# Reordered fill work around differential attention: adaLN columns from sums, a ring of four chunks, own keys through ScalarE

### What does this kernel compute?

```python
mod = silu(c) @ w_ada + b_ada                     # (B, 6D)
sh1, sc1, g1, sh2, sc2, g2 = split(mod, 6)
h = x * (1 + sc1) + sh1
q, k, v_a, z = split(h @ w_in, [512, 1024, 1536]) # z is 1024 wide
# 4 heads, two softmax maps each over 64 channels, causal
a = (softmax(q1 k1^T / 8) - lam * softmax(q2 k2^T / 8)) v_a
a = rms_norm(a, subln_g) * (1 - 0.2)
u, vs = split(gelu(z), 2)                         # spatial gating in chunks of 128
g_out = u * (tril(w_spatial) @ layer_norm(vs) + b_spatial)
x = layer_norm(ALPHA * x + (1 + g1) * (concat(a, g_out) @ w_out))
h = x * (1 + sc2) + sh2
f = (silu(h @ w_gate) * (h @ w_up)) @ w_down      # 2816 wide
x = layer_norm(ALPHA * x + (1 + g2) * f)
```

### What was edited?

- For shift and scale, `mt` multiplies the unsummed 128 rows of `acc` with a column of ones, eight times, so that `mf` and the copied row go; `mf` remains for the two gates that need a row.
- The ring of key and value chunks has four buffers instead of three, and its first three loads are issued before the second slot's projections.
- The own block's keys (`k` with t = 0) are evacuated by ScalarE instead of VectorE.
- The gating groups `s` of the former slot stand between the query groups, not between the own value groups; the next slot's `x` steps stand between the own value groups, not between the query groups.
- The queries' load stands right behind their store (or behind the second batch of the former slot, if that is later), not three batches before use.
- The transposes `t` of the next slot stand between the parts of the last two down groups, no longer ahead of them.
- A PSUM bank is taken in the order of last use among those that no group is open in, so that a transpose can run while a down group is open.
- At the start: lambda and the spatial weights are prepared behind the first slot's projections; the small loads and the first loads of `w_in` are issued at other places.

```diff
--- before.py
+++ after.py
@@ -91,8 +91,8 @@
 
 
 def mod_steps(i):
-    return ([("mc", i, kc) for kc in range(8)] + [("mb", i), ("mf", i, 0), ("mf", i, 1)]
-            + ([("mt", i)] if PARTS[i] not in (2, 5) else []))
+    return ([("mc", i, kc) for kc in range(8)] + [("mb", i)]
+            + ([("mf", i, 0), ("mf", i, 1)] if PARTS[i] in (2, 5) else [("mt", i)]))
 
 
 def z_tail(j):
@@ -108,22 +108,22 @@
 def kvz(j, tail):
 
     zn1, zn2, sg = tail
-    out = x_steps(j, 1, 0, 8) + x_steps(j, 0, 0, 8) if j == 0 else []
+    out = x_steps(j, 1, 0, 8) if j == 0 else []
     for h in range(4):
-        out += two("k", j, 1, h) + (x_steps(j, 0, 2 * h, 2 * h + 2) if j > 0 else [])
+        out += two("k", j, 1, h) + x_steps(j, 0, 2 * h, 2 * h + 2)
     out += [("kst", j, 1)]
     for h in range(4):
         out += two("k", j, 0, h) + zn1[h:h + 1]
-    out += [("kst", j, 0)] + ([("lam",), ("ws",), ("lam2",)] if j == 0 else [])
+    out += [("kst", j, 0)]
     for tb in range(4):
         out += two("v", j, 1, tb) + zn2[tb:tb + 1]
     out += [("vst", j, 1)]
     for tb in range(4):
-        out += two("v", j, 0, tb) + sg[tb:tb + 1]
-    out += sg[4:] + [("vst", j, 0)]
+        out += two("v", j, 0, tb) + (x_steps(j + 1, 1, 2 * tb, 2 * tb + 2) if j + 1 < NSLOT else [])
+    out += [("vst", j, 0)]
     for h in range(4):
-        out += two("q", j, h) + (x_steps(j + 1, 1, 2 * h, 2 * h + 2) if j + 1 < NSLOT else [])
-    out += [("qst", j)]
+        out += sg[h:h + 1] + two("q", j, h)
+    out += sg[4:] + [("qst", j)]
     return out + [("zv", j, tb) for tb in range(4)] + [("zu", j, g) for g in range(4)]
 
 
@@ -136,6 +136,15 @@
 
 def stage_t(j):
     return [("t", j, kc) for kc in range(8)]
+
+
+def down_and_t(j):
+
+    t, d = stage_t(j + 1), down(j, 6) + down(j, 7)
+    out = []
+    for k in range(6):
+        out += [t[k], d[k]]
+    return out + t[6:]
 
 
 def stage_gu(j):
@@ -170,7 +179,7 @@
             out += [("ml", j + 2)]
         if 1 <= g < 5:
             out += [("ln1b", j + 1, g - 1)]
-    return out + stage_t(j + 1) + down(j, 6) + down(j, 7)
+    return out + down_and_t(j)
 
 
 def attention(n0, n1):
@@ -186,8 +195,6 @@
     for n in range(n0, n1):
         j, h, half, i, pairs, en, first, last = BATCHES[n]
         out.append([("u", n)] + ends.get(n, []))
-        if j + 1 < NSLOT and n == FIRST[j + 1] - 3:
-            out[-1].append(("ql", j + 1))
         if last:
             out[-1].append(("ep1", j, h, half))
     return out
@@ -230,7 +237,7 @@
         order += mod_steps(i)
     none = ([], [], [])
     order += kvz(0, none)
-    order += [("ql", 0)]
+    order += [("ql", 0), ("ring",), ("lam",), ("ws",), ("lam2",)]
     first = kvz(1, z_tail(0))
     casts = [("cast", n) for n in range(20)]
     cut = first.index(("vst", 1, 1)) + 1
@@ -245,8 +252,9 @@
     order += weave(attention(6, 148), rest + [("tr1",)])
     zn1, zn2, sg = z_tail(NSLOT - 1)
     a0 = stage_a(0)
-    fill = zn1 + [("pad",)] * 6 + zn2 + a0[:10] + sg[:2] + a0[10:] + sg[2:] + [("ml", 1)]
-    fill += [("pad",), ("ln1b", 0, 0), ("ln1b", 0, 1), ("pad",), ("ln1b", 0, 2), ("ln1b", 0, 3), ("pad",)] + stage_t(0) + [("tr2",)]
+    fill = zn1 + [("pad",)] * 6 + zn2 + a0 + [("ml", 1)] + sg[:2]
+    fill += [("pad",), ("ln1b", 0, 0), ("ln1b", 0, 1)] + sg[2:4] + [("pad",), ("ln1b", 0, 2), ("ln1b", 0, 3)] + sg[4:] + [("pad",)]
+    fill += stage_t(0) + [("tr2",)]
     for j in range(NSLOT - 1):
         fill += stage_gu(j)
         if j + 1 < NSLOT - 1:
@@ -256,15 +264,19 @@
     d = [down(last - 1, g) for g in range(8)]
     order += [("tail",)] + d[0] + [("epb", last, 3, 1), ("epc", last, 3, 1), ("epd", last, 3, 1)] + d[1]
     order += [("ep2", last, 3, 1), ("fin", last, 3), ("mst", last, 3), ("ml", last)] + d[2] + d[3] + stage_a(last) + d[4]
-    order += [("ln1b", last, 0), ("ln1b", last, 1)] + d[5] + [("ln1b", last, 2), ("ln1b", last, 3)] + stage_t(last)
-    order += d[6] + d[7] + stage_gu(last)
+    order += [("ln1b", last, 0), ("ln1b", last, 1)] + d[5] + [("ln1b", last, 2), ("ln1b", last, 3)]
+    order += down_and_t(last - 1) + stage_gu(last)
     for g in range(8):
         order += down(last, g)
         if g >= 4:
             order += [("ln2a", last, g - 4)]
         if g >= 5:
             order += [("ln2b", last, g - 5), ("yst", last, g - 5)]
-    return order + [("ln2b", last, 3), ("yst", last, 3)]
+    order += [("ln2b", last, 3), ("yst", last, 3)]
+    for j in range(1, NSLOT):
+
+        order.insert(max(order.index(("qst", j)), order.index(("u", FIRST[j - 1] + 2))) + 1, ("ql", j))
+    return order
 
 
 def group_key(step):
@@ -279,32 +291,40 @@
     return None, False, False
 
 
+def by_act(key):
+    return key[0] in EVAC_ACT or (key[0] == "t" and key[2] % 2 == 1) or (key[0] == "k" and key[2] == 0)
+
+
 def group_tables(order):
 
 
     number, bank, evac, before = {}, {}, {}, {}
     count = {"a": 0, "d": 0}
-    holder = {}
+    holder, open_ = {}, set()
     few, many = [6, 7], [6, 7, 0, 1, 2, 3, 4, 5]
-    rot, turn = many, 0
+    rot = list(many)
     for step in order:
         if step[0] == "att":
-            rot, turn = few, 0
+            rot = list(few)
         if step[0] == "tail":
-            rot, turn = many, 0
+            rot = list(many)
             for b in range(6):
                 holder.pop(b, None)
         key, begins, ends = group_key(step)
         if key is None:
             continue
         if begins:
-            bank[key] = rot[turn % len(rot)]
-            turn += 1
-            before[key] = holder.get(bank[key])
-            holder[bank[key]] = key
+            b = [x for x in rot if x not in open_][0]
+            rot.remove(b)
+            rot.append(b)
+            bank[key] = b
+            open_.add(b)
+            before[key] = holder.get(b)
+            holder[b] = key
         if ends:
+            open_.discard(bank[key])
             number[key] = len(number) + 1
-            by = "a" if (key[0] in EVAC_ACT or (key[0] == "t" and key[2] % 2 == 1)) else "d"
+            by = "a" if by_act(key) else "d"
             count[by] += 1
             evac[key] = (by, count[by])
     return number, bank, evac, before
@@ -373,7 +393,7 @@
     TILES, TILE_END = weight_tiles(ORDER)
     TPOS = {t: i for i, t in enumerate(TILES)}
     NW = 6
-    NR = 3
+    NR = 4
     NB_ = len(BATCHES)
 
     with ExitStack() as st:
@@ -426,10 +446,9 @@
         uT = f32(127104, 2048).rearrange("p (g n) -> p g n", g=4)
         goT = b16(135296, 2048).rearrange("p (g n) -> p g n", g=4)
         acc = f32(139392, 1024)
-        modrow = f32(143488, 1024)
         wst = [f32(114816 + 8192 * i, 2048) for i in range(2)]
-        lamt = f32(131200, 256)
-        wspt = f32(132224, 512).rearrange("p (g s) -> p g s", g=4)
+        lamt = f32(135296, 256)
+        wspt = f32(136320, 512).rearrange("p (g s) -> p g s", g=4)
 
         x1 = [[f32(49152 + 16384 * s + 4096 * tb, 1024) for tb in range(4)] for s in range(2)]
         L1G, L1B, L2G, L2B = [f32(81920 + 4096 * i, 1024) for i in range(4)]
@@ -579,12 +598,11 @@
                     q = 8 * step[1] + step[2]
                     if q < 12 or 16 <= q < 44:
                         chunk_load(q + 4)
-                    if q in (6, 9):
-                        wi_load((q - 6) // 3)
-                    if q == 12:
+                    if q in (8, 10):
+                        wi_load((q - 8) // 2)
+                    if q == 11:
                         for kc in range(8):
                             x_load(0, kc)
-                        small_loads()
                         wi_load(2)
                         wi_load(3)
                     if step[2] == 0 and step[1] > 0:
@@ -596,6 +614,7 @@
                     if tau + 1 < 16:
                         x_load(tau + 1, kc)
                     if tau == 0 and kc == 7:
+                        small_loads()
                         for s in range(4, 10):
                             wi_load(s)
                         for q in range(16, 20):
@@ -762,9 +781,9 @@
                     for g in range(4):
                         ins = e.transpose(out=bk[:, g * 128:(g + 1) * 128], in_=wspt[:, g, :], identity=ident[:, :])
                 elif kind == "mt":
-                    evacuated(e, ("mf", step[1], 1))
+                    e.wait_ge(mod_acc, step[1] + 1)
                     for kc in range(8):
-                        ins = e.matmul(out=bk[:, kc:kc + 1], lhsT=modrow[0:1, kc * 128:(kc + 1) * 128], rhs=ones_t[0:1, 0:1],
+                        ins = e.matmul(out=bk[:, kc:kc + 1], lhsT=acc[:, kc * 128:(kc + 1) * 128], rhs=ones_t[:, 0:1],
                                        start=(kc == 0), stop=True, skip_group_check=True)
                 elif kind == "k":
                     j, t, h, half = step[1:]
@@ -905,17 +924,24 @@
                     e.wait_ge(lam_sum, 1)
                     e.activation(out=lsum[:, 2:4], in_=lsum[:, 0:2], func=AF.Exp).then_inc(lam_exp, 1)
```

(32 more changed lines are left out.)

### What did one profiled run look like?

One profiled execution on the slowest core, in us unless ns is written; L12 is line 12 of the kernel. 1 busy time (PEld: TensorE's weight loads), 2 busy tenths in 40 slices (PEclk: granted clock), 3 DMA queues, 4 the chain that ended last, 5 costly groups with the idle time before them and its releaser, 6 DMA issues.

```text
span 2725.5 us, 57187 instructions; the slowest of 8 cores (2700.8 to 2725.5 us)
## 1 busy us (share of the span) xinstructions
PE 2453.3 (90%) x20700; PEld 1363.9 (50%) x20700; DVE 1321.1 (48%) x2673; ACT 1316.0 (48%) x1454; POOL 522.0 (19%) x392
## 2 busy tenths in 40 slices
PE   2877898889888699999999999999989999999896
PEld 1334454445455355555555555555545555555443
DVE  4266584665655533544444444443434344344564
ACT  0323445455455366555556555555555555565010
POOL 0021120220221212005002300500230050014044
PEclk9898899999999899999999999999999999999998
DMA  8956777758534735445635644564454436355352
GB/s 217 270 133 170 167 173 184 209 161 209 160 112 142 246 127 164 160 150 164 213 134 163 216 169 140 166 212 145 153 187 163 168 118 224 123 185 183 122 186 85
DMA packets 179928, 461.79 MB, mean 169 GB/s; under 512 B 17478, under 2 KB 55110, under 8 KB 159948
## 3 DMA queue, kind: packets, MB, share of 16 engines
q1 hardware_dynamic: 103052, 303.44, 33.8%
q10 hardware_dynamic: 73728, 135.30, 16.5%
q0 software_dynamic: 2880, 19.40, 4.7%
HBM read 431.20 MB, written 65.67 MB: 182 GB/s over the span
## 4 chain that ended last, share of the span: by engine, by line
PE 73%; DVE 8%; DMA 8%; issue 4%; ACT 3%; SPq 2%; POOL 1%; ACTq 1%; DVEq 0%; POOLq 0%
PE pst L843 21%; PE pst L725 17%; PE pst L854 10%; PE pst L707 10%; PE pst L824 3%; DMA Kr<-KTs 2%; PE pst L776 2%; PE pst L783 2%; PE pst L804 2%; PE pst L790 2%; PE pst L797 2%; ACT PT L899 2%; DMA R<-w_in 1%; DMA QT<-Qs 1%; PE pst L831 1%
## 5 line engine op out<-in xcount | busy, mean ns | idle before, releaser
L899 ACT ACTIVATE PT<-pst 128x1024 bf16<-128x1024 f32 x992 | 961.0, 1022 | 713.0 <-PE pst L707 711.3
L843 PE MATMUL pst<-R 128*128 128x512 bf16 x2816 | 653.4, 381 | 15.7 <-DVE R L1176 10.3
L725 PE MATMUL pst<-Vr,PT 128*128 128x129 bf16 x8832 | 616.1, 223 | 10.8 <-DMA Vr<-Vs 8.2
L725 PEld LDWEIGHTS pst<-Vr,PT 128*128 128x128 bf16 x8832 | 515.0, 99 | 136.5 <-issue 136.3
L707 PE MATMUL pst<-QT,Kr 64*128 64x256 bf16 x4480 | 367.7, 277 | 52.4 <-DMA QT<-Qs 20.7
L843 PEld LDWEIGHTS pst<-R 128*128 128x128 bf16 x2816 | 265.3, 98 | 297.4 <-issue 27.0
L854 PE MATMUL pst<-R 128*128 128x512 bf16 x1408 | 321.8, 379 | 3.3 <-DVE R L1176 2.4
L707 PEld LDWEIGHTS pst<-QT,Kr 64*128 64x128 bf16 x4480 | 169.4, 95 | 297.1 <-issue 274.8
L1168 DVE SCALAR_TENSOR_TENSOR R<-R,pst 128x512 f32<-128x512 f32 x176 | 120.8, 686 | 323.6 <-ACT R L953 322.9
L1236 POOL TENSOR_TENSOR small<-small 128x2 f32<-128x2 f32 x64 | 47.4, 741 | 1059.7 <-DVE small L1112 1059.7
L953 ACT ACTIVATE R<-pst 128x512 f32<-128x512 f32 x176 | 105.1, 597 | 240.5 <-PE pst L843 232.9
(11 more groups left out here) (108 smaller groups left out, 2077.3 us busy)
## 6 DMA issues: line engine op xcount, KB each, us to landing
Vr<-Vs ACTq DMA_DIRECT2D x256, 260.0 KB, 4.8
Kr<-KTs ACTq DMA_DIRECT2D x256, 256.0 KB, 4.3
R<-wg_b SPq DMA_DIRECT2D x40, 1024.0 KB, 6.4
R<-wu_b SPq DMA_DIRECT2D x40, 1024.0 KB, 7.2
R<-xT SPq DMA_DIRECT2D x128, 256.0 KB, 10.8
R<-wd_b SPq DMA_DIRECT2D x32, 1024.0 KB, 6.7
R<-w_ada SPq DMA_DIRECT2D x48, 512.0 KB, 7.0
R<-wo_b SPq DMA_DIRECT2D x16, 1024.0 KB, 6.9
```

The costliest lines, as they stand in the source:

```text
L725: ins = e.matmul(out=Oacc(m, tb), lhsT=PT[n % 2][:, pair, m, t, tb * 128:(tb + 1) * 128], rhs=Vr[r][:, (i + 2 * pair + t) % 8, 0:129], sta ...
L843: ins = e.matmul(out=bk, lhsT=tile_of(wk, j, fg)[:, kc, fl * 128:(fl + 1) * 128], rhs=hT2[:, kc, :], start=(kc == 0), stop=(kc == 7))
L899: e.activation(out=dst, in_=src, func=AF.Exp, scale=0.125).then_inc(p_rdy, 1)
```

### How fast was the old version?

| what | before |
| --- | --- |
| time, median of 3 runs | 2738.06 us (2730.11 to 2777.83) |
| profiled execution, its own time | 2727.05 us |
| its span, slowest core (core 5) | 2725.5 us |
| spans of the eight cores | 2700.8 to 2725.5 us |
| PE busy | 2453.3 us, 90% |
| PE weight loads busy | 1363.9 us, 50% |
| DVE (VectorE) busy | 1321.1 us, 48% |
| ACT (ScalarE) busy | 1316.0 us, 48% |
| POOL (GpSimd) busy | 522.0 us, 19% |
| busy share of the 16 DMA engines at 100 to 130 us | 0.98 |
| PE busy in 0 to 34, 34 to 68, 68 to 100, 100 to 130 us | 6.92, 12.09, 25.86, 23.04 us |
| PE busy in 300 to 600, 600 to 900, 900 to 1100 us | 265.44, 262.02, 177.05 us |
| PE busy in 1400 to 1700, 1700 to 2000, 2000 to 2300 us | 293.08, 289.57, 281.63 us |
| PE busy in 2600 to 2725 us | 103.94 us |

### Did it help?

Change in run time: -2.7%.

| what | before | after |
| --- | --- | --- |
| time, median | 2738.06 us | 2663.51 us |
| ratio after to before | | 0.9734, 95% interval 0.9712 to 0.9755 |
| profiled execution, its own time | 2727.05 us | 2662.7 us |
| span of the slowest core | 2725.5 us | 2660.8 us |
| mean span of the eight cores | 2714.0 us | 2653.7 us |

The kernel is 2.7% faster, 74.6 us by the medians.

What follows compares the result with a forecast made beforehand. The prediction took TensorE's matmuls as the bound. Gains of 66 us, less 10 us for own-key evacuations and 10 us for waits turning up again, left 46 us: 2690 us, 8 times in 10 between 2655 and 2728 us.

Steps and rivals of the forecast that it cites:

- the bound: Whole kernel: TensorE's matmuls fill 90% of the span; the change can win its idle time and some matmuls.
- the three largest parts: TensorE's waits: queries arriving late, 18 us; GpSimd's normalised values, 17 us; late V and K chunks, 11 us to be saved.
- own keys: ScalarE's queue: 32 added evacuations at about 0.60 us, 19 us, mostly falling into slack; 10 us taken as cost.
- the start: Start of the kernel: two of the removed broadcast matmul pairs save about 5 us, because loads stand behind the other half.
- the sums: Sums' broadcasts: four of six matmul pairs go, 3.77 us each; 7.5 us saved in attention, about 5 us at the start.
- the transposes: Next slot's transposes placed between down groups: a gain of 3 us.
- gating: Spatial gating: 24.9 us of waits in six stops for GpSimd's normalised values; two thirds should go, 17 us.
- the queries: Queries arrive late three times for 20.7 us; fetched as soon as they are stored, they save 18 us.
- the chunks: Chunks of V and K arrive late for 16.3 us; a third chunk in flight should save 11 us.
- the query groups: Query groups' wait for VectorE, 14.2 us, loses perhaps 5 us with keys and gating out of the way.
- The discount: TensorE's waits: 10 us subtracted from the gains because a removed wait partly turns up at the next one.
- The feared way to end slower: Attention: ScalarE waits for own-key groups, an exponential about 3 us late at each of 24 groups, 72 us, ending near 2763 us.

### Why was the prediction right, and where it fell short?

The forecast was 2690 us, a gain of 48 us, within 2655 to 2728 us; the kernel took 2663.51 us, a gain of 74.6 us. The direction, the bound (TensorE's idle time in the first slots of attention) and the three largest parts were named rightly. Several terms of the sum were not, and what lies between 48 and 74.6 us is made of them and, for about 10 us, of the executions: the two that were profiled differ by only 64.4 us. The misses went both ways: own keys and clock gave more than was taken, the start, the end, the sums and the transposes less. That they left the result inside the range is in part luck.

The main cause: three of the changed placements together remove late arrivals that TensorE stood for in slots 0 to 3. The kernel before with only these three, gating between the query groups, the queries' load right behind their store, and four ring buffers, took 2666.72 us, a ratio of 0.9753 against 0.9734 for the whole change. By the mean of the eight cores it shortens slots 0 to 3 by 46 us, from 750.5 to 704.3 us. The whole change shortens them by 62 us, but begins attention 5 us later and ends 5 us slower. The other parts (sums, own keys, transposes, order of banks, start) were, but for the own keys, not undone alone; which of them gives the further 15.5 us in these slots is not shown beyond the 7 us of the own keys and about 4 us of the sums.

**The waits.** The prediction took 17 of 24.9 us for gating, 18 of 20.7 us for the queries, 11 of 16.3 us for the chunks and 5 of 14.2 us for the query groups, and subtracted 10 us because a removed wait partly turns up at the next one: 41 us. As a sum this was close. The idle time between the first exponential and slot 4 fell by 39.8 us (108.4 to 68.6 us on the cores with complete records), and 5.4 us more went in slots 4 to 7, where a stop of 8.8 us for the last slot's queries ended. The discount has the right sign. By the mean of the eight cores the waits for GpSimd's values (25.2 us) and for the queries (17.7 us) vanished and those for chunks fell from 11.2 to 2.2 us, 52 us together where 46 us were taken, and yet the idle time fell by 45 us, as other waits took their place. With gating and queries alone repaired, the waits for chunks grew from 11.2 to 18.0 us.

**What the waits' list could not tell** is what one part is worth once the others are repaired. With the queries' load alone put back to three batches before use, TensorE waited 49.9 us for queries in six stops, not 20.7 us in three, and the kernel was 56 us slower by its ratio (45 us by the mean span). Gating and queries alone gave 36 us, near the 35 us taken for them; the fourth buffer then added 31 us by the ratios (0.9868 to 0.9753), where 11 us were taken. Putting one part back costs 22 us (gating), 45 us (queries) and 14 to 19.5 us (ring) by mean spans, over 80 us in all, more than the 60.3 us that the whole change gains there: the parts are worth more in each other's company.

**The clock was left out of the sum.** After a stop of 5.72 us four projection matmuls took 1.91 us instead of 1.03 us. The stops of over 2 us up to slot 4 fell from 17 to 8 a core, and the granted clock of the stretch up to slot 4 rose from 0.94 to 0.97 by the mean of the cores. With its matmuls unchanged, the kernel with the three parts was busy for 13.4 us less there (641.2 to 627.8 us; 17.4 us between the two slowest cores). These 13 to 17 us are the largest term that the prediction lacked.

**The sums.** It took 3.77 us for each removed pair of broadcast matmuls, read at the start of the kernel, and used it inside attention, 7.5 us for two pairs. Inside attention a pair takes 1.93 us, so the term is 3.9 us. At the start it expected a gain of 5 us and the kernel lost 5: attention begins at 163.2 us before and at 168.3 us after, by the mean of the cores. The start is bounded by the loads of `w_in`, which end at 106 to 107 us in both kernels, and the own value groups now wait behind them: the stop of 28.6 us for ScalarE's first key evacuation. With the own keys back on VectorE, attention began 3 us sooner.

**Own keys on ScalarE.** It took 10 us as their cost. With this part put back alone, cores 4 to 7 had a median span of 2654.6 us, the changed kernel 2655.0 and 2653.6 us. The balance is nothing, out of 7 us gained in slots 0 to 3 and 5 us lost at the start and the end. The feared way to end slower, an exponential 3 us late at each of 24 groups, did not happen: TensorE's waits for the results of the exponentials without a bias fell from 17.6 to 15.4 us.

**Transposes and query groups.** It took 3 us for the transposes and got nothing. Their waits for VectorE went from 19.6 us (12.6 + 7.0) to 17.3 us (8.8 + 8.5) in the listed lines. But TensorE now stands 5.0 us for ScalarE's evacuations of transposes instead of 3.9 us, and 2.1 us in one stop for one of VectorE's, which it did not do before. The end of the kernel, from the last batch to the last instruction, grew from 210.3 to 215.5 us. That the interleaving caused these 5 us is argued only: the kernels of the study with it have 213.2 to 215.6 us there, those without it 209.3 to 211.8 us, but it was not undone alone, and with the own keys back on VectorE 2 us of the 5 are gone. The query groups' wait for VectorE fell from 14.2 to 4.8 us, and 5.4 us for ScalarE took part of its place: 4 us of the 5 taken.

### What carries over to other kernels?

Read a list of waits as what shows through, not as what is late: the queries of slot 3 showed no wait in the kernel before, and with only their old place put back into the changed kernel the same load let TensorE stand for 13.82 us. Before pricing a set of repairs, compare each transfer's issue time and landing with the time at which its consumer would come if the other stops were gone. Then move each load to an earlier place that its buffer allows, and price a stop of some microseconds on TensorE with the slower matmuls behind it. Read the stretches on all cores: the start looked neutral between two cores and was 5 us slower by the mean of eight.

### What did the runs show of the hardware?

The stops on TensorE cost more than their length here. At 816.54 us, behind 5.72 us of idling, identical groups took 1.91 and 1.04 us instead of 1.03 and 0.61 us, and the granted clock of the 9 us around was 0.71, a mix of its two levels, 1.2 and 2.4 GHz; the next 9 us had 1.00. Over the stretch of slots 0 to 3 this came to 13 us of TensorE's busy time by the mean of the cores, 17 us between the slowest ones. The Trainium skill, "DMA: Bandwidth & Descriptors", Rules for kernel authors, advises to issue a DMA early, compute, and wait late. The trace agrees: a 512 KB load of queries issued at 590.44 us let TensorE stand for 13.82 us, and the same load right behind its store left no wait in the list.

FP32 broadcast matmuls were slow at the start: a pair took 3.77 us at 26 us and 1.93 us at 861 us. The windows view gives a granted clock of 1.00 for both places, but this core's first clock record is at 69 us, so the value before it is no reading. A ratio of 1.95 would fit the lower of the two levels; no record shows it.
